# Expert down projection split by slots over parts of the array, with scatters in halves and quarters

**Trace summary.** How to read it: one execution, slowest core, us unless ns; L and a number is a source line. 1 busy time by engine, 2 the same in 40 slices (tenths; PEclk the granted TensorE clock), 3 DMA queues, 4 the chain that set the end, 5 groups by cost and what they waited for, 6 DMA issues and landing times.

```text
span 1758.4 us, 47922 instructions
## 1 busy us (share of the span) xinstructions
PE 1693.0 (96%) x19932; PEld 1148.8 (65%) x19933; DVE 640.6 (36%) x1302; ACT 243.6 (14%) x457; POOL 661.2 (38%) x802
## 2 busy tenths in 40 slices
PE   6999999999999999999979999999999999999993
PEld 4566467777777777777634456677777777777661
DVE  4545363333232333232364054532332332332217
ACT  0046110101110110110113112001101101101110
POOL 0300015455555555555100000555555555455530
PEclk9999999999999999999989999999999999999997
DMA  7660049999999999999762124599999999999974
GB/s 307 189 200 1 29 192 346 383 384 396 388 386 390 393 388 393 395 389 388 254 238 95 48 112 199 220 390 392 384 391 388 388 391 394 387 386 392 387 261 153
DMA packets 109031, 535.78 MB, mean 305 GB/s; under 512 B 20977, under 2 KB 23673, under 8 KB 59041
## 3 DMA queue, kind: packets, MB, share of 16 engines
q1 hardware_dynamic: 65808, 435.58, 60.8%
q0 software_dynamic: 36640, 80.81, 17.6%
q10 hardware_dynamic: 6512, 18.39, 2.8%
HBM read 502.44 MB, written 65.80 MB: 323 GB/s over the span
## 4 chain that ended last, share of the span: by engine, by line
PE 93%; DVE 4%; DMA 2%; issue 1%; ACT 0%; SPq 0%; DVEq 0%
PE ps L567 91%; DMA ring<-in_exp_w_up 2%; PE ps L843 1%; PE ps L582 1%; DVE xres L1154 1%; DVE work L1143 1%; DMA lnp<-in_ln_in_b 0%; DVE xres L1191 0%; DVE xres L1391 0%; DVE xres L1157 0%; DVE work L1259 0%; DVE xres L1335 0%; PE ps L809 0%; DVE work L1342 0%; DVE work L1145 0%
## 5 line engine op out<-in xcount | busy, mean ns | idle before, releaser
L567 PEld LDWEIGHTS ps<-work,ring 128*64 128x64 f32 x16384 | 680.9, 139 | 89.4 <-issue 83.7
L567 PE MATMUL ps<-work,ring 128*64 128x96 f32 x16384 | 704.7, 247 | 3.9 <-DMA ring<-in_exp_w_up 1.7
L567 PE MATMUL ps<-ring,work 128*96 128x512 f32 (+1 forms) x1152 | 525.2, 601 | 0.0
L1580 POOL DMA_INDIRECT xperm<-tokens,work x384 | 394.5, 1027 | 188.1 <-POOL work L1575 109.4
L567 PEld LDWEIGHTS ps<-ring,work 128*96 128x96 f32 (+1 forms) x1152 | 180.7, 166 | 249.3 <-issue 233.8
L1599 POOL DMA_INDIRECT sum<-work x128 | 189.7, 1482 | 393.0 <-DVE work L1350 309.7
L1359 DVE TENSOR_TENSOR work<-work,ps 128x192 f32<-128x192 f32 x128 | 45.3, 354 | 612.2 <-PE ps L567 488.6
L996 ACT ACTIVATE work<-ps,work 96x512 f32<-96x512 f32 x128 | 87.5, 684 | 765.5 <-PE ps L567 765.5
L1350 DVE TENSOR_SCALAR work<-ps,work 96x512 f32<-96x512 f32 x128 | 95.4, 745 | 200.9 <-PE ps L567 200.9
L567 PE MATMUL ps<-ring,xT 128*128 128x512 f32 (+1 forms) x384 | 156.6, 567 | 0.0
L567 PE MATMUL ps<-xT,ring 128*128 128x512 f32 (+3 forms) x384 | 140.5, 523 | 0.0
(11 more groups left out here) (133 smaller groups left out, 696.7 us busy)
## 6 DMA issues: line engine op xcount, KB each, us to landing
ring<-in_exp_w_gate SPq DMA_DIRECT2D x128, 1024.0 KB
ring<-in_exp_w_up SPq DMA_DIRECT2D x128, 1024.0 KB
ring<-in_exp_w_down SPq DMA_DIRECT2D x128, 1024.0 KB, 22.9
sum<-work POOLq DMA_DIRECT2D x16, 512.0 KB, 11.6
xperm<-tokens,work POOLq DMA_INDIRECT x384
ring<-in_o_w_in SPq DMA_DIRECT2D x8, 768.0 KB
tokens<-xperm POOLq DMA_DIRECT2D x8, 512.0 KB, 2.9
xperm<-sum ACTq DMA_DIRECT2D x8, 512.0 KB, 6.5
```

What stands on the lines that cost most here:

```text
L567: return nc.tensor.matmul(o, lhsT, rhs, start=first, stop=last)
L1580: pool.indirect_dma_start(out=xg[:, u, k, :], out_offset=None, in_=xs[l].rearrange("t (a c) -> (t a) c", a=4), in_offset=bass.IndirectOffs ...
```

**Old kernel.**

| what | value |
|---|---|
| median of 3 executions | 1759.52 us (1759.47 to 1760.19) |
| the profiled execution's own time | 1760.15 us |
| its span | 1758.4 us |
| TensorE matmul busy | 1693.0 us (96%) |
| VectorE busy | 640.6 us (36%) |
| ScalarE busy | 243.6 us (14%) |
| GpSimd busy | 661.2 us (38%) |
| moved by DMA | 535.78 MB, mean 305 GB/s |
| down matmuls with others of that form (L567, 128x512 with 96 slots) | 525.2 us in 1152 |

**Computes.**

```python
def expert_block(args):          # one block of routed tokens of one expert
    toks, rw, e = args
    xb = x_pad[toks]                                   # gather rows of 1024
    hb = jax.nn.silu(xb @ w_gate[e]) * (xb @ w_up[e])  # 1024 -> 256
    return (hb @ w_down[e]) * rw[:, None].astype(xb.dtype)   # 256 -> 1024
...
routed = jax.ops.segment_sum(yb.reshape(P, D), row_tok, num_segments=T + 1)[:T]
shared = (jax.nn.silu(xt @ sh_gate) * (xt @ sh_up)) @ sh_down
return (routed + shared).reshape(B, S, D)
```

**Modification.** The down matmuls of an expert are split by slots. Slots 0 to 63 go through two matmuls that write partitions 0 to 63 (columns 0 to 511 of the result) and 64 to 127 (columns 512 to 1023) of one PSUM bank. Slots 64 to 95 go through four that write groups of 32 partitions with 256 columns each in the next bank. All 128 partitions of both banks are now scaled and copied, and two indirect DMAs scatter them: rows as halves (2 KB pieces) and as quarters (1 KB pieces). Small matmuls and three VectorE operations spread the slots' weights and row numbers over the 128 partitions, once for every four experts. Copies of index columns move from GpSimd to ScalarE. The order of ranks over slots is new. Of the fourth expert, the down weights are requested first of all, its gate weights after the shared expert's gate matmuls, and its up weights after the shared up matmuls; before, all three waited for the gather of the second expert.

```diff
@@ load_experts (SyncE)
-                for u in range(SLOTS):
+                last = slot_of(IT_EXP[l] + SLOTS - 1)
+                load_down(l, SLOTS - 1, last)
+                for u in range(SLOTS - 1):
                     sp.wait_ge(*frees[u])
-                    if u == SLOTS - 1:
-                        sp.wait_ge(gathered[1], 16 * BLOCKS * (l * E // 4 + 1))
                     load_gate_up(l, u, slot_of(IT_EXP[l] + u))
                     load_down(l, u, slot_of(IT_EXP[l] + u))
+                for part, shared in ((0, 2), (1, 4)):
+                    sp.wait_ge(shg_mm, 4 * l + shared)
+                    load_half(l, SLOTS - 1, last, part)
@@ TensorE
+                def spread_slots(q):
+
+                    pe.wait_ge(pi_mid, 2 * q + (l * 2 * QUADS + 2))
+                    for k in range(4):
+                        mm(ps[32 * k:32 * k + 32, 7, 416:424], ident[0:NB, 64:NB], pi_spread[0:NB, :], True, True)
+                    for h in range(2):
+                        ins = mm(ps[64 * h:64 * h + 64, 7, 408:416], ident[0:NB, 0:64], pi_spread[0:NB, :], True, True)
+                    ins.then_inc(spread_mm, 1)
...
-                    for hf in range(2):
-                        for c in range(FC):
-                            ins = mm(ps[0:NB, bank + hf, :], hT[:, u % 2, c, :], d[:, c, hf * 512:(hf + 1) * 512],
-                                     c == 0, c == FC - 1)
+                    for c in range(FC):
+                        for h in range(2):
+                            mm(ps[64 * h:64 * h + 64, bank, :], hT[:, u % 2, c, 0:64], d[:, c, 512 * h:512 * h + 512],
+                               c == 0, c == FC - 1)
+                    for c in range(FC):
+                        for k in range(4):
+                            ins = mm(ps[32 * k:32 * k + 32, bank + 1, 0:256], hT[:, u % 2, c, 64:NB],
+                                     d[:, c, 256 * k:256 * k + 256], c == 0, c == FC - 1)
                     ins.then_inc(down_mm, 1)
@@ ScalarE, half_out
-                    nc.scalar.activation(ysb[0:NB, b, 512:1024], ps[0:NB, bank, :], ACT.Copy,
-                                         scale=w_slot[0:NB, bass.ds(m, 1)]).then_inc(y_act, 1)
+                    nc.scalar.activation(y_quarters[:, b, :], ps[:, bank, 0:256], ACT.Copy,
+                                         scale=w_slot[:, bass.ds(m * 2 + 1, 1)]).then_inc(y_act, 1)
@@ VectorE, half_out
-                    nc.vector.tensor_scalar(ysb[0:NB, b, 0:512], ps[0:NB, bank, :], w_slot[0:NB, bass.ds(m, 1)], None, ALU.mult)\
+                    nc.vector.tensor_scalar(y_halves[:, b, :], ps[:, bank, :], w_slot[:, bass.ds(m * 2, 1)], None, ALU.mult)\
                         .then_inc(y_dve, 1)
@@ GpSimd, scatter
-                    pool.indirect_dma_start(
-                        out=acc[l][b], out_offset=bass.IndirectOffsetOnAxis(ap=idx_cur[0:NB, u:u + 1], axis=0),
-                        in_=ysb[0:NB, b, :], in_offset=None, bounds_check=T - 1, oob_is_err=False,
-                        compute_op=ALU.add).then_inc(scattered[b], 16)
+                    for a, (rows, parts) in enumerate(((y_halves, 2), (y_quarters, 4))):
+                        pool.indirect_dma_start(
+                            out=acc[l][b].rearrange("t (a c) -> (t a) c", a=parts),
+                            out_offset=bass.IndirectOffsetOnAxis(ap=idx_cur[:, 2 * b + a:2 * b + a + 1], axis=0),
+                            in_=rows[:, b, :], in_offset=None, bounds_check=parts * T - 1, oob_is_err=False,
+                            compute_op=ALU.add).then_inc(scattered[b], 16)
@@ rank_of_slot
-    return np.arange(NB) % (NB // 16) * 16 + np.arange(NB) // (NB // 16)
+    s = np.arange(NB)
+    first = s % 32 // 8 * 2 + s // 32 + 8 * (s % 8)
+    rest = 64 + (s - 64) // 8 + 4 * (s % 8)
+    return np.where(s < 64, first, rest)
```

More of the change, by code:

```diff
@@ L88, in build @@
         lnp = sb("lnp", [P, 2, D])
-        consts = sb("consts", [P, 128 + 512 + 64 + NB + 2 + 33])
+        consts = sb("consts", [P, 128 + 512 + 64 + NB + 2 + 33 + 2])
         ident = consts[:, 0:128]
@@ L98, in build @@
         quarter = consts[:, 738 + NB:739 + NB]
+        which_half, which_quarter = consts[:, 739 + NB:740 + NB], consts[:, 740 + NB:741 + NB]
         bconsts = sb("bconsts", [P, 256 + 12], BF16)
@@ L169, in build @@
         pi_idx, pi_wt = pi_w[:, 24:28], pi_w[:, 28:32]
[L170 to L176, removed]
+        pi_spread = pi_w[:, 32:40]
+        idx_f = ix_w[:, 0:E]
+        cnt_tab = ix_w[:, E:2 * E].bitcast(I32)
+        w_slot = ix_w[:, 2 * E:4 * E]
+        idx_tab = ix_w[:, 4 * E:6 * E].bitcast(I32)
+        cnt_max = ix_w[:, 6 * E:6 * E + 1].bitcast(I32)
+        idx_cur = ix_w[:, 6 * E + 4:6 * E + 12].bitcast(I32)
+        of_idx = ix_w[:, 6 * E + 12:6 * E + 13].bitcast(I32)
+        of_f, of_w1, of_w2, of_wt = (ix_w[:, 6 * E + 13 + i:6 * E + 14 + i] for i in range(4))
         idx4_tab = ix4_w[:, 0:BLOCKS * E].bitcast(I32)
@@ L190, in build @@
         of_sil = sil_w[:, 0:FC * NB].rearrange("p (c s) -> p c s", c=FC)
-        ysb = y_w.rearrange("p (b d) -> p b d", b=2)
+        y_halves = y_w[:, 0:1024].rearrange("p (b c) -> p b c", b=2)
+        y_quarters = y_w[:, 1024:1536].rearrange("p (b c) -> p b c", b=2)
+        of_y = y_w[:, 0:D]
         sh_sil = sh_w[:, 0:FC * T].rearrange("p (c t) -> p c t", c=FC)
@@ L273, in build @@
         down_mm, y_dve, y_act = sem("down_mm"), sem("y_dve"), sem("y_act")
+        spread_mm = sem("spread_mm")
         counts_read = sem("counts_read")
@@ L416, in body @@
                 dve.wait_ge(s["of_ix"], q * 4 + 4)
[L417 removed]
+                nc.vector.tensor_scalar(of_y[0:NB, :], ps[0:NB, 4:6, :].rearrange("p b c -> p (b c)"), of_wt[0:NB, :],
                                         None, ALU.mult).then_inc(s["of_y"], 1)
             for b in range(2):
[L422 removed]
+                dve.wait_ge(scattered[b], 32 * (l + 1) * E // 2)
             dve.wait_ge(y_dve, (l + 1) * E)
@@ L499, in _, with load_half @@
             load_shared(IT_SH0, 0)
+            def load_half(l, e, slot, part):
+                dst, name = expert(slot)[part], ("exp_w_gate", "exp_w_up")[part]
+                sp.dma_start(dst, t[name][l, bass.ds(e, 1), :, :].rearrange("a (p j) f -> p (a j) f", j=NK))\
+                    .then_inc(slot_full[slot], 16)
             def load_gate_up(l, e, slot):
[L502 to L505, removed]
+                for part in range(2):
+                    load_half(l, e, slot, part)
             def load_down(l, e, slot):
@@ L534, in load_experts @@
                 load_down(l, E - 1, slot_of(IT_EXP[l] + SLOTS - 1))
-            load_experts(0, [(four_mm, 4), (wout_mm, NT), (wout_mm, NT), (shg_mm, 4)])
+            load_experts(0, [(four_mm, 4), (wout_mm, NT), (wout_mm, NT)])
             def load_owin(n):
@@ L557, in _ @@
             load_shared(IT_SH1, 1)
-            load_experts(1, [(u_mm, 8), (wout_mm, 2 * NT), (wout_mm, 2 * NT), (shg_mm, 8)])
+            load_experts(1, [(u_mm, 8), (wout_mm, 2 * NT), (wout_mm, 2 * NT)])
             overflow_sp(sp, 1)
@@ L676, in moe @@
                 pick_table(0)
-                shared_in(u, 1, 6).then_inc(shg_mm, 1)
+                shared_in(u, 1, 6, 0, 2 * P)
+                spread_slots(0)
+                shared_in(u, 1, 6, 2 * P, T).then_inc(shg_mm, 1)
                 base = l * E
@@ L733, in moe @@
                     expert_step(n, n % SLOTS, n == 0, n == 1)
+                    if n % SLOTS == 1:
+                        spread_slots(n // SLOTS + 1)
                 with pe.Fori(2, QUADS - 1) as q:
@@ L737, in moe @@
                         expert_step(q * SLOTS + u, u)
+                        if u == 1:
+                            spread_slots(q + 1)
                 for u in range(SLOTS):
@@ L986, in moe, with gather_index, expert_step @@
                     nc.scalar.activation(sh_sil[:, c, :], ps[:, 1 + c, :], ACT.Silu).then_inc(sh_silu, 1)
+                base = l * E
+                act.wait_ge(idx4_done, l * QUADS + 1)
+                nc.scalar.activation(idx4_cur[:, 0:4 * BLOCKS], idx4_tab[:, 0:4 * BLOCKS], ACT.Copy).then_inc(idx_cp, 4)
                 act.wait_ge(shg_mm, 4 * (l + 1))
-                base = l * E
                 def half_out(m, b, first, bank=5):
+                    if not first:
+                        act.wait_ge(scattered[b], (m - b) * 16 + 32 * (l * E // 2))
+                    nc.scalar.activation(idx_cur[:, 2 * b:2 * b + 2], idx_tab[:, bass.ds(m * 2, 2)], ACT.Copy)
                     act.wait_ge(down_mm, m + (base + 1))
-                    if not first:
-                        act.wait_ge(scattered[b], (m - b) * 8 + 16 * (l * E // 2))
-                    nc.scalar.activation(ysb[0:NB, b, 512:1024], ps[0:NB, bank, :], ACT.Copy,
-                                         scale=w_slot[0:NB, bass.ds(m, 1)]).then_inc(y_act, 1)
-                def expert_step(n, u, first):
```

(52 more changed lines are left out.)

7 lines of the change are left out of this document (2 added, 5 removed).

**Estimate beforehand.** TensorE and the DMA engines were taken as both full in the expert loops, with most of the saving becoming waits for weights. 1759.5 us less 18 kept plus 9 for scatters gave 1750 us, range 1728 to 1778 us.

**After the run.** The edit cost 2.3% of the run time.

The changed kernel took 1801.56 us (median of 3, 1798.42 to 1801.69) against 1759.52 us: a ratio of 1.0231, with a 95% interval of 1.0217 to 1.0244. It is slower by 42 us, outside the forecast range.

What follows compares the result with a forecast made beforehand.

Steps and rivals of the forecast that it cites:

- Step 1: Expert loops: TensorE and DMA engines both full, so nearly all of the 117 us saved turns into waits for weights.
- Step 2: Scatters in 2 and 1 KB pieces instead of 4 KB: 0.07 us more an expert, 9 us in all.
- strongest way to a slower kernel: Each scatter piece costs full DMA engines a fixed time: 0.3 us more an expert, loops lose 38 us against 18, 1779 us.
- Step 3: Order of gathers and scatters on GpSimd's queue: the prediction gave no term or size for it.
- Step 4: Down matmuls in the expert loops: 3.67 to about 2.75 us, 0.92 us an expert, 117 us over 128 experts.
- rival on the fast side: Expert loops: transfers have room, so TensorE's 117 us come out, 1642 us; chance one in fifteen.
- Step 5: Per layer: load slack about 6 us or none, shorter last downs 2 us, early fourth expert 4 us; 18 us saved.

**Why the prediction was wrong.**

The forecast was 1750 us (1728 to 1778); 1801.56 us was measured, and it is slower, not faster.

**The main cause.** The result rows go out as 2 KB and 1 KB pieces, by two indirect DMAs of 128 entries each instead of one of 96, and that fills GpSimd's software queue with packets: in the whole execution 59168 where there were 36640, 176 more an expert, for the same bytes. In a loop whose DMA engines are already full, gathers and scatters then land too late. With the rows scattered in halves by two DMAs, and nothing else of the change, the kernel before became 34.3 us slower (1793.79 against 1759.47 us). With the scatter of the quarters alone taken out of the changed kernel, one run took 1752.02 us, below the kernel before.

**Step 1: the DMA engines are full, so a faster down is given back.** Right, but by another door. The forecast expected most of the 117 us that TensorE saves to come back as waits for weights. In the changed kernel TensorE never waited for them: VectorE waited 291 us of 510 for gathered tokens, and TensorE for VectorE. Only with the quarters' scatter removed did the weights become the limit (18.6 us of TensorE's waits for the up weights in 510 us), and there the step inside the loops was 9.38 and 9.41 us against 9.38 us before: the shorter down, with the tables and 32 more packets an expert beside it, gained nothing in the middle of the loops.

**Step 2: the price of smaller pieces, 0.07 us an expert and 9 us in all.** This is the step that failed. It was worked out as a tenth of the software queue's engine time beyond its bytes, with no term for the number of entries. The forecast's strongest way to a slower kernel had the right direction, a fixed cost for each piece, with 0.3 us an expert and 1779 us, and was still too small. The pages of the whole executions (before, rows in halves in the kernel before, changed; queue: packets, MB, share of 16 engines):

```profile
q1 hardware_dynamic: 65808, 435.58, 60.8%
q0 software_dynamic: 36640, 80.81, 17.6%
...
q1 hardware_dynamic: 65808, 435.58, 60.2%
q0 software_dynamic: 50976, 80.85, 18.7%
...
q1 hardware_dynamic: 65808, 435.58, 60.3%
q0 software_dynamic: 59168, 80.91, 19.1%
```

The software queue alone held the engines for 309 us before (17.6% of 1758.4 us) and for 344 us in the changed kernel (19.1% of 1799.8 us): 34 us more, 0.27 us an expert, where the forecast had 9 us. The packets of the weights' queue, the same in number and bytes, took 16 us more as well. The same reading for each kernel:

| kernel | time | step in loop 1, loop 2 | software queue's packets | both queues' engine time | us with fewer than 4 software packets, of 510 |
|---|---|---|---|---|---|
| before | 1759.5 us | 9.38, 9.38 us | 36640 | 1379 us | 109 |
| before, rows in halves | 1793.8 us | 9.56, 9.62 us | 50976 | 1415 us | 6 |
| changed | 1801.6 us | 9.83, 9.88 us | 59168 | 1429 us | 9 |
| changed, gathers one expert earlier | 1784.9 us | 9.69, 9.76 us | 59168 | 1420 us | 0 |
| changed, quarters skipped | 1784.1 us | 9.70, 9.67 us | 59168 | 1411 us | 19 |
| changed, quarters not issued | 1752.0 us | 9.38, 9.41 us | 40736 | 1391 us | 82 |

The step is the mean of 48 experts, from one gate start of TensorE to the next. Engine time is the share of the queues q0 and q1 times the profiled span. The last column counts, from the packets' starts, the stretches of 1 us between 330 and 840 us in which the software queue started fewer than four packets. Two things had no term in the forecast:

- The number of entries, not only the bytes. The packets rose by exactly the entries of the scatters and 16 for each DMA: from 96 + 16 to 256 + 32 an expert, 176 more (22528 by 128). By the packets' sizes in the trace 72 of the 176 carry data, 88 are skipped entries of 8 bytes, and 16 come with the added DMA. Before, the software queue had next to nothing to send in a fifth of the stretch (109 of 510 us); in the changed kernel, and in the kernel before with halves, it had hardly a pause left. Late gathers fit that.

- Skipped entries. An entry whose row is out of bounds moves nothing, and is a packet all the same. With nearly all quarters skipped the software queue kept its 59168 packets, and the time was 1784.10 us, 32.1 us above the kernel without that scatter. Part of the 32.1 us may be GpSimd's own issue time of 1.9 us an expert, which the run left in.

How a packet delays the others is not shown. Plain engine time fits roughly: it rose by 36 us for the halves in the kernel before, which became 34 us slower, and by 50 us in the changed kernel, which became 42 us slower with a few us saved elsewhere. But a packet's time in full engines holds what it waits for there, so the sum is no independent proof. The other reading is turns between the two queues. The Trainium skill, page "DMA: Bandwidth & Descriptors", section "Queues, rings and completion order", says that each engine goes round the queues it has work for packet by packet. No run here shows it, nor that its packets, which hold several descriptors, are the packets counted in these traces. The equal counts of the two queues in the changed kernel (22619 and 22487 from 330 to 840 us) are no evidence for it: they follow from the entries, and stood the same with the down loads cut to 64 KB (24311 and 24314), where the engines had room. Nor is it strictly one for one: from 622 to 623 us of the changed kernel 99 packets of the software queue started beside 47 of the weights'. No run changed the turns alone. GpSimd's issue of a second scatter is also in every slower kernel of the table: it held nothing up with the down loads cut to 64 KB, but under full loads it lengthens the same trip, and its share is not separated.

**Step 3: the order of requests.** The forecast had no term for it, and it is worth 16.7 us of the 42: with each gather asked for one expert earlier the changed kernel took 1784.91 us. The gather stands behind the scatter on GpSimd, and with a second scatter and a landing time of 9.67 us the trip from a scaled result through scatter, gather and landing to the token turn is as long as two expert steps (nearly 19 us). The remaining 25 us stayed, with VectorE's wait moved to the landing of the scatters (14.80 us for one).

**Step 4: TensorE saves 0.92 us an expert, 117 us in all.** The down term was nearly right: 3.67 became 2.89 us, 0.78 us or, with the overlap at the edges, 0.91 us a step (9.04 to 8.13). The total was not. With the down loads cut to 64 KB, so that TensorE is full again, one run took 1720.61 us, 39 us below before. Two losses had no term. A slot table added 2.80 us to a step in place of 1.35, and the spreading matmuls 0.2 us to another, together about 0.4 us an expert or some 50 us. And 14 of the 128 gate and up blocks ran in part at a granted clock of one half, about 21 us in all, where before the clock was 1.00 over both loops. So even the forecast's rival on the fast side, 1642 us with all 117 us kept, was out of reach by TensorE alone.

**Step 5: 18 us kept from slack, shorter tail and early load.** Once the quarters' scatter was gone, the whole change showed 7.5 us. The early load of the fourth expert, counted as 8 us, is worth 4 us at best: with the old order of loads the time was 1805.65 us, within the spread of the runs.

**What to carry to other kernels.**

When indirect DMAs share the engines with a stream that keeps them full, count the packets of the software queue for each unit of the loop (here one for each entry of a scatter, skipped ones included, and 16 for each DMA), and look how much of the time that queue has no packet to send, before cutting rows into smaller pieces to save matmul columns. A wait that stands at 0.5 us in a trace says nothing on how much room it had: work out the whole trip from the release of a buffer through issue and landing, and how many steps it may take. And look at what a faster engine's own small work costs after the change, here the slot tables, and at its granted clock, in a run where nothing else binds.

**What the runs showed of the hardware.**

- A skipped entry of a scatter is not free: each scatter had one packet for each of its entries and 16 more, and with nearly all of 128 entries out of bounds the software queue kept its 59168 packets.
- Beside full weight loads the software queue can start more packets than the weights' queue in a short stretch. In the view of 622 to 623 us of the changed kernel:

```profile
q1 hardware_dynamic: 47, 0.31, 74.0%
q0 software_dynamic: 99, 0.04, 15.3%
```

- Two groups of 64 partitions work side by side in float32, and so do four groups of 32: 8 instructions in groups of 64 with 512 columns and 16 in groups of 32 with 256 took 2.89 us together, against 3.67 us for 8 with 512 columns on all 96.
- The same 16 small matmuls of a slot table took 0.84 us before and 2.17 us after, also in the run without waits for transfers (2.18 us). The weight loads behind them were as far apart. No run looked for the cause.
- TensorE's granted clock had a mean of 0.989 over the span before and 0.975 after. In the changed kernel it was 0.83 from 350 to 360 us, where TensorE was busy 7.57 of 10 us, and 1.00 from 340 to 350 us, where it was busy throughout; before, it was 1.00 over the whole loop. That is a drop from the 2.4 GHz level to the 1.2 GHz level for a part of such a stretch. Where the drop fell into gate and up, it took 7.16 us in place of 5.50, as here in the changed kernel:

```profile
421.37 7.16 PE L579 MATMUL ps<-work,ring 128*64 128x96 f32 x128
```

No run looked for what brings the clock down; in full loads it hides in part behind the other waits, and what it costs there is not shown.
